# A decoder layer's input loaded a second time by channel, in place of turns on TensorE

**Profiler page.** How to read it: one execution, slowest core, us unless ns; L and a number is a source line. 1 busy time by engine, 2 the same in 40 slices (tenths; PEclk the granted TensorE clock), 3 DMA queues, 4 the chain that set the end, 5 groups by cost and what they waited for, 6 DMA issues and landing times.

```text
span 1555.2 us, 13813 instructions
## 1 busy us (share of the span) xinstructions
PE 1351.3 (87%) x4410; PEld 710.2 (46%) x4410; DVE 1071.8 (69%) x2664; ACT 381.5 (25%) x1017; POOL 658.4 (42%) x541
## 2 busy tenths in 40 slices
PE   7999999888888888888888888888788889888787
PEld 5457886434444444444444444343344444444333
DVE  3535688787577677676777777767776676777664
ACT  2113344112222222222222222122222222222221
POOL 0000215454454555455555454454444554445441
PEclk9999999999899999999999999999998999999989
DMA  4650038999999999999999999999999999999995
GB/s 163 141 227 25 1 136 346 415 415 422 414 421 421 422 421 421 420 418 408 422 406 420 420 408 423 415 415 422 421 403 415 408 421 422 422 418 420 420 407 242
DMA packets 87181, 568.71 MB, mean 366 GB/s; under 512 B 10019, under 2 KB 15428, under 8 KB 20676
## 3 DMA queue, kind: packets, MB, share of 16 engines
q0 software_dynamic: 73728, 536.90, 83.6%
q1 hardware_dynamic: 13380, 30.93, 6.0%
HBM read 564.13 MB, written 3.67 MB: 365 GB/s over the span
## 4 chain that ended last, share of the span: by engine, by line
DMA 52%; PE 35%; DVE 7%; ACT 3%; issue 3%; POOL 1%; SPq 0%; DVEq 0%; ACTq 0%; POOLq 0%
DMA arena<-in_experts_du_dram,arena 49%; PE ps L1349 21%; DVE arena L944 5%; PE ps L1124 4%; DMA arena<-in_w_in_blocks_dram 2%; PE ps L1323 2%; PE ps L1288 2%; PE ps L1139 2%; ACT arena L556 1%; PE ps L1232 1%; DVE arena L956 1%; ACT arena L545 1%; PE ps L1214 1%; PE ps L1147 0%; PE ps L1256 0%
## 5 line engine op out<-in xcount | busy, mean ns | idle before, releaser
L1349 PE MATMUL ps<-arena 128*128 128x512 f32 x1588 | 763.5, 629 | 109.5 <-ACT arena L556 109.2
L373 POOL DMA_INDIRECT arena<-in_experts_du_dram,arena x409 | 509.6, 1246 | 478.4 <-PE ps L1349 400.1
L1349 PEld LDWEIGHTS ps<-arena 128*128 128x128 f32 x1588 | 315.2, 202 | 525.4 <-issue 378.7
L944 DVE CUSTOM_DVE_ANT_0 arena<-arena,wide 128x1024 f32<-128x1024 f32 x204 | 246.7, 1225 | 119.2 <-DMA arena<-in_experts_du_dram,arena 116.4
L944 DVE CUSTOM_DVE_ANT_0 arena<-arena 128x1024 f32<-128x1024 f32 x205 | 248.1, 1225 | 109.4 <-DMA arena<-in_experts_du_dram,arena 108.5
L1349 PE MATMUL ps<-wide,arena 128*128 128x512 f32 x412 | 215.4, 649 | 73.4 <-ACT arena L556 73.2
L545 ACT ACTIVATE arena<-arena 128x4 f32<-128x4 f32 (+2 forms) x133 | 27.3, 205 | 920.2 <-DVE arena L944 920.2
L373 POOL DMA_INDIRECT wide<-in_experts_du_dram,arena x103 | 131.2, 1274 | 211.6 <-PE ps L1349 192.9
L556 ACT ACTIVATE arena<-ident,arena 128x128 f32<-128x128 f32 x500 | 160.6, 390 | 46.3 <-DVE arena L956 46.3
L1349 PEld LDWEIGHTS ps<-wide,arena 128*128 128x128 f32 x412 | 78.5, 201 | 175.7 <-ACT arena L556 96.0
L1124 PE MATMUL ps<-arena 128*128 128x512 f32 x192 | 85.9, 609 | 0.6 <-DMA arena<-in_w_in_blocks_dram 0.6
(11 more groups left out here) (177 smaller groups left out, 1032.2 us busy)
## 6 DMA issues: line engine op xcount, KB each, us to landing
arena<-in_w_in_blocks_dram SPq DMA_DIRECT2D x17, 512.0 KB, 7.6
arena<-in_experts_du_dram,arena POOLq DMA_INDIRECT x409
wide<-in_w_query_dram SPq DMA_DIRECT2D x5, 1024.0 KB, 9.8
wide<-in_w_out_dram SPq DMA_DIRECT2D x1, 4096.0 KB, 18.7
h<-in_x_dram SPq DMA_DIRECT2D x4, 512.0 KB, 5.2
arena<-in_w_query_dram SPq DMA_DIRECT2D x2, 1024.0 KB, 8.5
wide<-in_experts_du_dram,arena POOLq DMA_INDIRECT x103
line_scratch<-arena SPq DMA_DIRECT2D x1, 1536.0 KB
```

The costliest lines, as they stand in the source:

```text
L373: gp.indirect_dma_start(rows[b], None, experts_du, bass.IndirectOffsetOnAxis(ap=idx[:, (q // PH) % 2, q % PH * TOPK + i:q % PH * TOPK + i ...
L944: v.tensor_tensor_reduce(down, down, xn2[s // SLOTS % 2], 1.0, 0.0, ALU.mult, ALU.add, pre[:, s % 16:s % 16 + 1]).then_inc(sem("dots"), 1)
L1349: last = mm(acc(t, b)[:], diag(s), up[:, b * 512:(b + 1) * 512], start=(s % SLOTS == 0), stop=False, skip_group_check=True)
```

**Old kernel.**

| what | value |
| --- | --- |
| time, median of 3 | 1557.53 us (1556.05 to 1560.4) |
| time of the profiled execution | 1556.94 us |
| its span in the trace | 1555.2 us |
| TensorE (PE) busy | 1351.3 us, 87% |
| VectorE (DVE) busy | 1071.8 us, 69% |
| chain that ended last | DMA 52%, PE 35%, DVE 7%, ACT 3% |
| transfers of the experts, share of 16 DMA engines' span | 83.6% |

**Task.**

```python
SEQ, D_MODEL = 512, 1024

def rms_norm(x, w):
    return x * rsqrt(mean(x * x, axis=-1, keepdims=True) + EPS) * w

def hybrid_mixer(xn, w_in, ...):
    proj = xn @ w_in            # (512, 1024) @ (1024, 2312)
    q, k, v, z, xbc, dt_raw = split(proj)
    xbc = silu(causal_depthwise_conv(xbc, conv_w, conv_b))
    # scores of attention get rel_bias[t5_bucket(dist)]
    ...

h = x + hybrid_mixer(rms_norm(x, norm_mix), ...)
h = h + peer(rms_norm(h, norm_ffn), ...)     # 65,536 gathered experts
out = rms_norm(h, norm_final)
```

**Modification.** The host hands in x a second time, laid out by channel (`x_t`: for each tile, 128 channels on partitions, then k, then 128 tokens). Those four loads go into xnT directly, and VectorE scales them there in place. The turns on TensorE are gone. xnT's order is now tile, k, token, so a matmul over 512 tokens reads four pieces of 128 columns. In SyncE's queue come: x_t's first tile, norm_mix, block 0, the other tiles of x_t, block 1, then x itself, the bias inputs, and block 2 onwards. On TensorE the row factors' matmul and the bias line's matmul stand behind blocks 1 and 2 (the third block) and no longer behind block 0.

```diff
--- before.py
+++ after.py
@@ -86,7 +86,7 @@
 GROUP_OF = [i for i, (_, _n) in enumerate(itertools.chain(*GROUPS)) for _ in range(_n)]
 
 
-def layer(nc, x, w_in_blocks, w_vd, norm_mix, conv_w, conv_b, dt_bias, a_log, d_skip, ssd_norm_w, sinks, w_out,
+def layer(nc, x, x_t, w_in_blocks, w_vd, norm_mix, conv_w, conv_b, dt_bias, a_log, d_skip, ssd_norm_w, sinks, w_out,
           rel_bias, bucket_line, norm_ffn, w_query, keys1_t, keys2_t, experts_du, norm_final, out):
     line_dram = nc.dram_tensor("line_scratch", (P, HEADS * LW), F32, kind="Internal").ap()
     with ExitStack() as ctx:
@@ -110,7 +110,7 @@
             return of[:, i * D:(i + n) * D]
 
 
-        xnT = slot(0, 4).rearrange("p (k t) -> p k t", k=KT)
+        xnT = slot(0, 4).rearrange("p (t k c) -> p t k c", t=NT, k=KT)
         ring = slot(4, RING).rearrange("p (s k c) -> p s k c", s=RING, k=KT)
         PAD = CONV - 1
         xraw = arena[:, 9 * D:9 * D + NXB * (SEQ + PAD)].rearrange("p (j t) -> p j t", j=NXB)
@@ -243,19 +243,25 @@
 
         @block.sync
         def _(sp):
+            def block_in(n):
+                sp.dma_start(ring[:, ring_slot(n)], w_in_blocks[n].rearrange("p (k c) -> p k c", k=KT)
+                             ).then_inc(sem(f"ring{ring_slot(n)}"), 16)
+
+            for t in range(NT):
+                sp.dma_start(xnT[:, t], x_t[t].rearrange("p (k c) -> p k c", k=KT)).then_inc(sem(f"xt_in{t}"), 16)
+                if t == 0:
+                    sp.dma_start(wmix[:], norm_mix).then_inc(sem("wmix_in"), 16)
+                    block_in(0)
+            block_in(1)
             for t in range(NT):
                 sp.dma_start(h[:, t, :], x[0, t * P:(t + 1) * P, :]).then_inc(sem(f"x_in{t}"), 16)
-                if t == 0:
-                    sp.dma_start(wmix[:], norm_mix).then_inc(sem("wmix_in"), 16)
-            for n in range(NBLK):
+            sp.dma_start(buckets, bucket_line).then_inc(sem("line_in"), 16)
+            sp.dma_start(rb[0:N_BUCKETS, :], rel_bias).then_inc(sem("line_in"), 16)
+            for n in range(2, NBLK):
                 if n >= RING:
                     sp.wait_ge(sem("step_ps"), steps_through(LAST_IN_RING[n]))
-                sp.dma_start(ring[:, ring_slot(n)], w_in_blocks[n].rearrange("p (k c) -> p k c", k=KT)
-                             ).then_inc(sem(f"ring{ring_slot(n)}"), 16)
-                if n == 0:
-                    sp.dma_start(buckets, bucket_line).then_inc(sem("line_in"), 16)
-                    sp.dma_start(rb[0:N_BUCKETS, :], rel_bias).then_inc(sem("line_in"), 16)
-                if n == 1:
+                block_in(n)
+                if n == 2:
                     sp.dma_start(cw, conv_w).then_inc(sem("conv_in"), 16)
                     sp.dma_start(cb, conv_b).then_inc(sem("conv_in"), 16)
                 if n == 4:
@@ -696,11 +702,11 @@
 
             dve.wait_ge(sem("wmix_in"), 16)
             for t in range(NT):
-                dve.wait_ge(sem("xT_ps"), t + 1)
+                dve.wait_ge(sem(f"xt_in{t}"), 16)
                 for b in range(2):
-                    go(v.tensor_tensor(xnT[:, 4 * b:4 * b + 4, t * P:(t + 1) * P],
-                                       ps[2 * t + b][:].rearrange("p (k t) -> p k t", k=4),
-                                       wmix[:, 4 * b:4 * b + 4].unsqueeze(2).to_broadcast([P, 4, P]), ALU.mult), "xT_sb")
+                    four = xnT[:, t, 4 * b:4 * b + 4, :]
+                    go(v.tensor_tensor(four, four, wmix[:, 4 * b:4 * b + 4].unsqueeze(2).to_broadcast([P, 4, P]),
+                                       ALU.mult), "xT_sb")
             dve.wait_ge(sem("sq_x"), NT)
             rms(ss[:, 8:12], ss[:, 0:4], 1.0 / D, "x_rms")
             dve.wait_ge(sem("r_all"), 1)
@@ -1097,18 +1103,12 @@
             mm = nc.tensor.matmul
             pe.wait_ge(sem("const"), LOADS["const"])
 
-            def turn_x(t):
-                pe.wait_ge(sem(f"x_in{t}"), 16)
+            def project_tile(t):
+
                 for k in range(KT):
-                    last = nc.tensor.transpose(ps[2 * t + k // 4][:, (k % 4) * P:(k % 4 + 1) * P],
-                                               h[:, t, k * P:(k + 1) * P], ident[:])
-                last.then_inc(sem("xT_ps"), 1)
-
-            def project_tile(t):
-
-                pe.wait_ge(sem("xT_sb"), 2 * t + 2)
-                for k in range(KT):
-                    last = mm(ps[0][:, t * P:(t + 1) * P], ring[:, 0, k, :], xnT[:, k, t * P:(t + 1) * P],
+                    if k % 4 == 0:
+                        pe.wait_ge(sem("xT_sb"), 2 * t + k // 4 + 1)
+                    last = mm(ps[0][:, t * P:(t + 1) * P], ring[:, 0, k, :], xnT[:, t, k, :],
                               start=(k == 0), stop=(k == KT - 1))
                 return last
 
@@ -1121,7 +1121,7 @@
                 elif n_step >= 4:
                     pe.wait_ge(sem("proj_out"), n_step - 3)
                 for k in range(KT):
-                    last = mm(bank[:], ring[:, ring_slot(b), k, :], xnT[:, k, :], start=(k == 0), stop=(k == KT - 1))
+                    last = mm(bank[:].rearrange("p (t c) -> p t c", t=NT), ring[:, ring_slot(b), k, :], xnT[:, :, k, :], start=(k == 0), stop=(k == KT - 1))
                 last.then_inc(sem("step_ps"), 1)
 
             def project_z(t):
@@ -1136,7 +1136,7 @@
                     pe.wait_ge(sem("z_taken"), t)
                 for i in range(4):
                     for k in range(KT):
-                        last = mm(ps[z_bank(t)][:, i * P:(i + 1) * P], xnT[:, k, t * P:(t + 1) * P],
+                        last = mm(ps[z_bank(t)][:, i * P:(i + 1) * P], xnT[:, t, k, :],
                                   ring[:, ring_slot(NXB + 5 + i), k, :], start=(k == 0), stop=(k == KT - 1))
                 last.then_inc(sem("z_ps"), 1)
 
@@ -1144,7 +1144,7 @@
                 pe.wait_ge(sem("wvd_in"), 16)
                 for t in range(NT):
                     for k in range(KT):
-                        last = mm(ps[6 + t // 2][:, t % 2 * VW:(t % 2 + 1) * VW], xnT[:, k, t * P:(t + 1) * P],
+                        last = mm(ps[6 + t // 2][:, t % 2 * VW:(t % 2 + 1) * VW], xnT[:, t, k, :],
                                   w_vd_sb[:, k, :], start=(k == 0), stop=(k == KT - 1))
                 last.then_inc(sem("step_ps"), 1)
 
@@ -1369,21 +1369,19 @@
                     mm(acc(t, b)[:], ident[:], h[:, t, b * 512:(b + 1) * 512], start=False, stop=False,
                        skip_group_check=True)
 
-            turn_x(0)
-            turn_x(1)
             pe.wait_ge(sem("ring0"), 16)
             project_tile(0)
-            turn_x(2)
             project_tile(1)
-            turn_x(3)
             project_tile(2)
             project_tile(3).then_inc(sem("step_ps"), 1)
+            project(1)
+            project(2)
             pe.wait_ge(sem("r_diag"), NT)
             mm(ps[5][:], ones[:], r_diag.rearrange("p t c -> p (t c)"), start=True, stop=True).then_inc(sem("r_ps"), 1)
             pe.wait_ge(sem("line_in"), 32)
             pe.wait_ge(sem("rb_ones"), 1)
             mm(ps[4][0:HEADS, 0:LW], rb[:], buckets, start=True, stop=True).then_inc(sem("line_ps"), 1)
-            for n_step in range(1, NXB):
+            for n_step in range(3, NXB):
                 project(n_step)
             project_values()
             project(S_K)
@@ -1547,7 +1545,7 @@
         return _np.ascontiguousarray(m.reshape(KT, P, m.shape[1]).transpose(1, 0, 2).reshape(P, -1))
 
     host = {
-        "x": g["x"], "w_in_blocks": _np.stack([by_rows(w[:, c]) for c in cols]), "w_vd": by_rows(w[:, v_dt]),
+        "x": g["x"], "x_t": g["x"][0].reshape(NT, P, KT, P).transpose(0, 3, 2, 1).reshape(NT, P, KT * P), "w_in_blocks": _np.stack([by_rows(w[:, c]) for c in cols]), "w_vd": by_rows(w[:, v_dt]),
         "norm_mix": g["norm_mix"][0].reshape(KT, P).T,
         "conv_w": g["conv_w"][0].reshape(CONV, NXB, P).transpose(2, 0, 1), "conv_b": g["conv_b"][0].reshape(NXB, P).T,
         "dt_bias": g["dt_bias"],
```

**After the run.** About level: a run takes 0.23% less time than it did.

The changed kernel takes 1554.27 us (median of 9, 1552.56 to 1556.26) against 1558.0 us for the kernel before (median of 9): ratio 0.9977, 95% interval 0.9968 to 0.9987, or 3.6 us less (2.0 to 5.0). The spans of the two traces are 1555.2 and 1550.8 us.

The account below looks back on a forecast made before the run. The bias line's spread, with block 7 queued behind it, was taken to bound the front: block 7 7.0 us earlier, less 3.0 for the new wait, net 4.0, giving 1553.5 us (1548.5 to 1558 in 8 of 10 cases).

Parts of the forecast that it names:

- The spread's start counts, not TensorE's: First 80 us: the gain is how much earlier the bias line's spread to DRAM starts, predicted 32.4 us, 5.8 earlier.
- Block 7 near 65.7 us, a wait of some 6 us: Projection: block 7 lands 7.0 us earlier; TensorE, ready near 59.5, turns some 6 of 13 us won into waiting.
- With block 6 no longer just ahead of the spread, block 7 lands 1.3 us sooner behind it: SyncE's queue: block 6 is long gone when the spread goes out, worth some 1.3 us more for block 7.
- The cause of block 7's lateness is its place in the queue: SyncE's queue: block 7, issued behind the spread on the same queue, lands only after it, near 65.7 us.
- TensorE starts at 6.27 us and ends block 0 near 16.4: Front of the projection: TensorE starts at 6.27 us, not 10.87, and block 0 ends near 16.4.
- the sum: Block 0's four tiles: the first takes 3.78 us, the second about 2.6, two more 3.79.
- The slow start behind the wait costs 3.0 us: Behind the new wait for block 7: the same 3.0 us lost as behind the old pause, 16.78 and not 13.7.
- the 4.0: Whole kernel: net gain of 4.0 us, after block 7's earlier landing and the cost of the new wait.
- What the front wins reaches the end: After the front: the TensorE chain carries the net 4.0 us into the expert stage and that to the end.
- The way to be slower: Projections reading xnT in four pieces: 0.06 us more per matmul, 7.7 us over 128, about 1561 us; slower: chance 0.09.

**Why the prediction came out nearly right, and the term that was off.**

The main cause: the change made TensorE about 12.5 us earlier at block 3 (32.11 instead of 44.63 us), but the spread of the attention bias line to DRAM takes 32 us, block 7 of the projection stands behind it in SyncE's queue, and the spread started only 5.4 us sooner (32.71 instead of 38.15). Most of the gain became a wait of 6.2 us for block 7 and a slow start behind it; 5.2 us were left in the trace at the value projection, 3.6 us (2.0 to 5.0) in the time. With the spread moved behind block 7 in the changed kernel, and nothing else altered, the wait was gone and the time was 1546.75 us, ratio 0.9925 (0.9902 to 0.9948): then about 11.7 us (8.1 to 15.3) of the front reach the end.

- **"The spread's start counts, not TensorE's": held.** Moving the spread behind block 7 in the kernel before gave 0.9995 (0.9984 to 1.0005), in the changed one it made the kernel 7.5 us faster. The place of the spread is worth something only once TensorE is ahead of it. With the turns kept and only factor and bias line moved behind the third block, TensorE was 6.8 us ahead at block 3, the spread was not, and the time rose to a ratio of 1.0012 (1.0001 to 1.0024).
- **Block 7 near 65.7 us, a wait of some 6 us: held.** It landed at 65.92, the wait was 6.2. The spread lasted 32.0 to 32.4 us in the traces of all six kernels, with blocks in flight beside it or not, so it could be carried over from the trace of before as a fixed length. In the stretches in which it moves alone it moves some 52 GB/s at a DMA share of 0.45 (the stretch 55 to 60 us of the changed kernel), against 405 GB/s at a full share for the blocks and weights right after. The Trainium skill, in "DMA: Bandwidth & Descriptors", section "Rules for kernel authors", says that the size of the slowest dimension of an access pattern caps the engines that a transfer uses; this spread's is the 8 heads. The share of 0.45 agrees with that (8 of 16 engines would be 0.5 at most), but no run here changed the pattern, so it is not shown.
- **With block 6 no longer just ahead of the spread, block 7 lands 1.3 us sooner behind it: held.** From the spread's issue to block 7's landing it was 34.5 us in the kernel before and 33.2 in the changed one. The two kernels with half of the change agree: 34.6 us with factor and line behind block 0, where block 6 again went out just ahead of the spread, and 33.2 with the turns kept and factor and line behind the third block, where it did not.
- **The cause of block 7's lateness is its place in the queue: held.** Issued ahead of the spread, it was there when TensorE came for it. The Trainium skill, in "DMA: Bandwidth & Descriptors", section "Queues, rings and completion order", says that each DMA engine takes the descriptors of one issuing engine's queue in ring order; this trace agrees, with block 7 landing 1.2 us after the spread's end though issued 31.6 us before that end. The blocks behind the spread were not held whole: between 40 and 55 us the changed kernel moved 98 to 110 GB/s, some 0.78 MB more than the spread's 52 GB/s would make, about half of the three blocks of 512 KB queued there (an estimate from these rates; which block the bytes belong to is not shown).
- **TensorE starts at 6.27 us and ends block 0 near 16.4: right end, wrong parts.** The start was taken from the second tile of x, which had block 0's new place in the queue. Block 0 landed at 7.77, 1.5 us later. That tile was early in the one trace that was read: in the two other kernels that keep the old head of the queue it released ScalarE at 7.29 and 7.75 us. But block 0's four tiles took 8.91 us and not the 10.2 of the sum. At the pace of the last two tiles of before (32 matmuls in 3.79 us) four would take 7.6, so the slow start cost 1.3 us and not 2.6. Block 0 ended at 16.77: two errors of 1.5 and 1.3 us cancelled, which is luck.
- **The slow start behind the wait costs 3.0 us: this term was mis-sized.** Block 7 took 8.68 us, 1.8 more than the 6.87 of a block at full clock, and 1.55 more than the 7.13 that block 7 took in the kernel before. I had taken the cost from the pause of before, where blocks 1 and 2 took 16.78 us and not 13.7. Behind that pause the granted clock was 0.50 from 27 to 33 us, for some 6 us of matmuls; behind the new wait it was so for 3.0 us of block 7. So the net at the value projection is 5.2 us and not 4.0. The interval of the time, 2.0 to 5.0 us, holds the 4.0 and leaves the 5.2 just outside. That the 4.0 came so close to the measured 3.6 is in part luck.
- **What the front wins reaches the end: held, as far as the scatter of the expert stage lets it be seen.** The gathers of the experts show it. The first gather in GpSimd's timeline from 150 to 300 us, of the kernel before, of the changed one and of the changed one with the spread behind block 7, in this order:

```profile
197.78 1.14 POOL L373 DMA_INDIRECT wide<-in_experts_du_dram,arena  x1 [9.15 <-DVE arena L928]
```

```profile
192.55 1.13 POOL L379 DMA_INDIRECT wide<-in_experts_du_dram,arena  x1 [9.14 <-DVE arena L934]
```

```profile
185.07 1.14 POOL L379 DMA_INDIRECT wide<-in_experts_du_dram,arena  x1 [9.13 <-DVE arena L934]
```

The first gather is 5.2 and 12.7 us sooner; the spans of these traces are 4.4 and 10.0 us shorter, the times 3.6 (2.0 to 5.0) and 11.7 (8.1 to 15.3). From the first gather to the end the six traces took 1357.4 to 1361.0 us. Whether about a microsecond of the front is lost behind it is not shown.
- **The way to be slower (four pieces of 128 columns make each matmul longer): did not come.** 80 matmuls took 34.33 us before and after, to the hundredth.
- **Both halves of the change are needed, as long as the spread stands ahead of block 7.** With x by channel but factor and bias line left behind block 0, TensorE paused 7.3 us for the factors and the time was that of before (ratio 1.0, 0.9989 to 1.0011). With the turns kept and only factor and line moved it was no faster (1.0012). Together they start the spread 5.4 us sooner, because what it waits for has changed. In the kernel before the bias line was copied at 28.43 us (first row below), but the spread stood in the queue behind block 6, whose load waits until block 1 is multiplied, and went out at 38.15. In the changed kernel block 6 went out by 24.0, and the spread waited 8.7 us for the copy of the bias line (second row):

```profile
27.95 0.48 ACT L419 ACTIVATE arena<-ps 8x384 f32<-8x384 f32 x1 [0.66 <-PE ps L1385]
```

```profile
SPq L277 <- ACT arena L425: 8.7, 1, 8.7
```

Not run was the kernel with the turns kept, factor and line behind the third block and the spread behind block 7. An estimate from the traces: TensorE reached block 3 at 37.81 us with the turns kept, five blocks take 34.33, so the values would begin near 72.1 where they began at 79.86, some 7.7 us sooner without any load by channel (12.7 with it). What the channel load is worth by itself once the spread is out of the way is therefore not shown.

**What to carry to other kernels.**

When work is taken off an engine that is always busy, look in the trace for the transfer that arrives just as the engine asks for it: here a wait of 0.6 us hid a second limit, which moved 5.4 us where TensorE moved 12.5. The spread of 32 us held up the block issued right behind it on the same queue until it had ended, so a short load that is needed sooner belongs ahead of such a transfer; one line of order was worth 7.5 us after the change and nothing measurable before it.

**What was not expected of the hardware.**

A wait of the same length did not cost the same behind it. After 6.2 us without a matmul block 7 took 8.68 us in the changed kernel and 9.68 us in the kernel before with only the line moved. Read in stretches of 1 us or less, the granted clock of the first was 0.50 (1.2 of 2.4 GHz) from 63 to 69 us, so for the first 3.0 us of block 7. In the second it fell later in the pause and was 0.50 from 70.5 to 76.5 us, for the first 4.9 us of block 7. Why it fell later there is not shown. The same table by stretches of the second kernel (its pause is from 65.5 to 71.65 us):

```profile
65.00:70.00 5.00, 0.47 (x2) 1.00 0.45 63
70.00:75.00 5.00, 3.35 (x4) 0.50 0.87 310
75.00:80.00 5.00, 5.00 (x11) 0.82 1.04 401
```

So the cost of a pause, taken from one trace, was a microsecond off for another.
